# Silu through tanh, and every reciprocal root as a power on GpSimd

### Which function is being tuned?

```python
def rmsnorm(x, g):
    return x * lax.rsqrt(jnp.mean(x * x, axis=-1, keepdims=True) + EPS) * g

def trunk_layer(x, c, pos, past, w):
    sh1, sc1, g1, sh2, sc2, g2 = ada_modulation(c, w['w_ada'], w['b_ada'])
    h = rmsnorm(x, w['norm1_g']) * (1.0 + sc1) + sh1                 # 1024 wide
    u, v, c_q, c_kv, k_r = jnp.split(h @ w['w_in'], IN_SPLITS, axis=-1)  # 512, 512, 384, 256, 32
    y_a = gmlp_mix(jax.nn.gelu(u), jax.nn.gelu(v), w['w_s'], w['b_s'])
    q = (rmsnorm(c_q, q_norm_g) @ w_uq)          # 8 heads of 64 + 32, each part normed, 32 rotated
    ckv, krope = rmsnorm(c_kv, kv_norm_g), rope(rmsnorm(k_r, kr_g), pos)
    k, vv = mla_keys_values(ckv, krope, w_ukv, kn_g)   # k_nope of 64 normed in each head
    y_b = attention(q, k, vv)                    # causal by chunks of 64
    x = x + g1 * (concat(y_a, y_b) @ w['w_out'])
    h2 = rmsnorm(x, w['norm2_g']) * (1.0 + sc2) + sh2
    gate, up = jnp.split(h2 @ w['w_ffn_in'], 2, axis=-1)             # 2816 each
    x = x + g2 * ((jax.nn.silu(gate) * up) @ w['w_ffn_out'])
```

### What was edited?

Silu(x) is written as 0.5 x (1 + tanh(x / 2)). ScalarE computes tanh(x / 2), a new VectorE operation adds 1 and multiplies by the gate in PSUM, and the product with `up` follows. The factor 0.5 is folded into the gate g2 with which `w_ffn_out` is multiplied in the preparation stage. Every Sqrt on ScalarE and every reciprocal on VectorE that belongs to a norm is taken out; GpSimd adds EPS and raises to the power -0.5 in their place, and the factors of the means move into the scales of the squares. The reciprocal of the softmax sums stays. The order of the work on TensorE is unchanged.

```diff
+        def rsqrt(out, in_, sem):
+            rows, w = out.ap[0][1], out.ap[1][1]
+            e.tensor_scalar(out=out, in0=in_, scalar1=EPS, scalar2=None, op0=ALU.add).then_inc(S["g_eps"], 1)
+            n_eps[0] += 1
+            q.wait_ge(S["g_eps"], n_eps[0])
+            e.tensor_tensor(out=out, in0=out, in1=CF(0, rows, C_MH, (1, w)), op=ALU.pow).then_inc(sem, 1)
+
+        def kv_rsqrt(bufs, rows, idx):
+            F_, _, _, _, _, ost, _, _, _ = bufs
+            q.wait_ge(S["v_krd"], idx + 1)
+            st = F_(0, rows, ost, (1, 8))
+            rsqrt(st, st, S["g_krt"])
...
 # GpSimd, query and key stage, after the rotary tables of the pair
+                    q.wait_ge(S["a_cqs"], idx + 1)
+                    rsqrt(F_(0, rows, X_ST, (1, 1)), F_(0, rows, X_ST, (1, 1)), S["g_cqr"])
+                    q.wait_ge(S["a_ks"], idx + 1)
+                    rsqrt(F_(0, rows, X_ST + 24, (1, 2)), F_(0, rows, X_ST + 24, (1, 2)), S["g_krc"])
...
 # after the casts of the latent, ahead of the rotation of q
+                    q.wait_ge(S["v_qrd"], B.c4 + tt + 1)
+                    rsqrt(F_(0, rows, X_ST + 2, (1, 16)), F_(0, rows, X_ST + 2, (1, 16)), S["g_qrc"])
...
 # after the copies of the rotated key
+                for tt in pair:
+                    kv_rsqrt(tile_bufs(tt % 2), rows, 16 + B.c4 + tt)
...
 # after the memsets of attention
+            for tt in range(B.NT):
+                q.wait_ge(S["a_sq"], cum5(n, 1) - B.NT + tt + 1)
+                rsqrt(RI(0, rows, 4310 + tt, (1, 1)), RI(0, rows, 4300 + tt, (1, 1)), S["g_rt"])
+            if B.nxt:
+                for tt in range(4):
+                    q.wait_ge(S["e_sq"], 4 * n + tt + 1)
+                    rsqrt(RI(0, 128, 4330 + tt, (1, 1)), RI(0, 128, 4320 + tt, (1, 1)), S["g_ert"])
...
 # ScalarE
-        def stats(rows, xin, junk, ss, rs, sq_sem, rt_sem, cnt):
-            e.activation(out=junk, in_=xin, func=AF.Square, accum_out=ss).then_inc(sq_sem, 1)
-            q.wait_ge(sq_sem, cnt + 1)
-            e.activation(out=rs, in_=ss, func=AF.Sqrt, scale=1.0 / D, bias=eps(rows)).then_inc(rt_sem, 1)
+        def stats(xin, junk, ss, sq_sem):
+            e.activation(out=junk, in_=xin, func=AF.Square, scale=D ** -0.5, accum_out=ss).then_inc(sq_sem, 1)
...
-                    e.activation(out=F_(0, rows, X_ST, (1, 1)), in_=F_(0, rows, X_ST, (1, 1)), func=AF.Sqrt, bias=eps(rows)).then_inc(S["a_cqr"], 1)
...
-                e.activation(out=RI(0, 128, (j % 2) * 512, (1, NQ)), in_=PS[2 * (j % 2)](0, 128, 0, (1, NQ)), func=AF.Silu).then_inc(S["a_sg"], 1)
+                e.activation(out=RI(0, 128, (j % 2) * 512, (1, NQ)), in_=PS[2 * (j % 2)](0, 128, 0, (1, NQ)), func=AF.Tanh, scale=0.5).then_inc(S["a_sg"], 1)
...
 # VectorE
-                    q.wait_ge(S["a_cqr"], idx + 1)
-                    e.reciprocal(out=F_(0, rows, X_ST, (1, 1)), in_=F_(0, rows, X_ST, (1, 1))).then_inc(S["v_cqr"], 1)
...
-                e.tensor_tensor(out=RK(0, 128, j * TB, (1, NQ)), in0=PS[2 * (j % 2) + 1](0, 128, 0, (1, NQ)), in1=RI(0, 128, (j % 2) * 512, (1, NQ)),
-                                op=ALU.mult).then_inc(S["v_at"], 1)
+                sg = RI(0, 128, (j % 2) * 512, (1, NQ))
+                e.scalar_tensor_tensor(out=sg, in0=sg, scalar=1.0, in1=PS[2 * (j % 2)](0, 128, 0, (1, NQ)), op0=ALU.add, op1=ALU.mult).then_inc(S["v_sg"], 1)
+                q.wait_ge(S["v_sg"], i + 1)
+                e.tensor_tensor(out=RK(0, 128, j * TB, (1, NQ)), in0=PS[2 * (j % 2) + 1](0, 128, 0, (1, NQ)), in1=sg, op=ALU.mult).then_inc(S["v_at"], 1)
```

More of the change, by code:

```diff
@@ L82 @@
 C_GQ, C_QRG, C_KRG, C_KVG, C_KNG, C_SC, C_SEL, C_ONE = 128, 192, 224, 256, 512, 576, 640, 896
-C_EPS = 960
+C_MH = 960
 C_QRS, C_KRS, C_GQ96 = 1024, 1056, 1088
@@ L138 @@
 SEMS = """
-ldc g_const v_gq v_ws p_ws v_wst v_bs a_silu ada0 ada1 ada2 bada p_ada v_ada p_mod v_mod v_cA p_gbc a_gbc
+ldc g_eps g_const v_gq v_ws p_ws v_wst v_bs a_silu ada0 ada1 ada2 bada p_ada v_ada p_mod v_mod v_cA p_gbc a_gbc
 prl0 prl1 prcA prcV prs0 prs1 g_vones
-ld_x ld_e a_sq a_rt v_rc v_xn p_nT a_hT e_sq e_rt e_rc e_xn
+ld_x ld_e a_sq g_rt v_xn p_nT a_hT e_sq g_ert e_xn
 p_u a_u p_v a_v st_v g_vb p_mix v_ya
-ld_tab0 ld_tab1 g_tab p_cq a_cqs a_cqr v_cqr v_cqn p_cqT a_cqT p_q a_qsq v_qrd a_qrt v_qrc v_qn g_q0 g_q1 p_qT a_qT v_qT
-p_ckv a_ks a_kr v_krc v_ckv g_k0 g_k1 st_kv0 st_kv1 st_kr0 st_kr1
-ldk0 ldk1 ldk2 ldk3 g_cb p_cT v_cT p_kv a_kv v_krd a_krt v_kr2 v_kn g_kr p_kT a_kT v_kT
+ld_tab0 ld_tab1 g_tab p_cq a_cqs g_cqr v_cqn p_cqT a_cqT p_q a_qsq v_qrd g_qrc v_qn g_q0 g_q1 p_qT a_qT v_qT
+p_ckv a_ks g_krc v_ckv g_k0 g_k1 st_kv0 st_kv1 st_kr0 st_kr1
+ldk0 ldk1 ldk2 ldk3 g_cb p_cT v_cT p_kv a_kv v_krd g_krt v_kn g_kr p_kT a_kT v_kT
 p_S a_exp g_mz p_PV a_osb v_rec p_bc v_yb
-p_wo v_wo p_gu a_sg v_at p_fo v_fo st_y
+p_wo v_wo p_gu a_sg v_sg v_at p_fo v_fo st_y
 ring0 ring1 ring2 ring3
@@ L231, in id_ @@
         return CB(0, n, B_ID, (1, n))
-    def eps(rows):
-        return CF(0, rows, C_EPS, (1, 1))
     def MSB(off, n):
@@ L504, in pool_program @@
         e.memset(CF(0, 128, C_GQ96 + 1, (1, 1)), 0.0).then_inc(S["g_const"], 1)
-        e.memset(CF(0, 128, C_EPS, (1, 1)), EPS).then_inc(S["g_const"], 1)
+        e.memset(CF(0, 128, C_MH, (1, 16)), -0.5).then_inc(S["g_const"], 1)
         e.memset(CF(0, 2, C_SEL, (1, 256)), 0.0).then_inc(S["g_const"], 1)
@@ L512, in pool_program @@
         e.memset(VS(0, 128, 64, (65, 256), (1, 1)), 1.0).then_inc(S["g_vones"], 1)
+        n_eps = [0]
+        def rsqrt(out, in_, sem):
[9 more added lines that the diff above has]
+            rsqrt(st, st, S["g_krt"])
         def ckv_cast(bufs, rows, idx):
@@ L544, in pool_program @@
                         krope_copy(kv_bufs(lane), 128)
+                    for lane in range(4):
+                        kv_rsqrt(kv_bufs(lane), 128, 4 * g + lane)
+                q.wait_ge(S["a_sq"], 1)
+                rsqrt(RI(0, rows, 4310, (1, 1)), RI(0, rows, 4300, (1, 1)), S["g_rt"])
                 q.wait_ge(S["a_v"], 1)
@@ L557, in pool_program @@
                     ins.then_inc(S["g_tab"], 1)
+                for tt in pair:
+                    F_, _ = SETS[tt % 2]
+                    idx = B.c4 + tt
+                    q.wait_ge(S["a_cqs"], idx + 1)
+                    rsqrt(F_(0, rows, X_ST, (1, 1)), F_(0, rows, X_ST, (1, 1)), S["g_cqr"])
+                    q.wait_ge(S["a_ks"], idx + 1)
+                    rsqrt(F_(0, rows, X_ST + 24, (1, 2)), F_(0, rows, X_ST + 24, (1, 2)), S["g_krc"])
                 for tt in pair:
@@ L892, in act_program @@
             q.wait_ge(S["p_gbc"], i + 1)
-            e.activation(out=XB(0, 128, (b * 2 + which) * 1024 + half * 512, (1, 512)), in_=PS[4 + i % 2](0, 128, 0, (1, 512)), func=AF.Copy).then_inc(S["a_gbc"], 1)
+            e.activation(out=XB(0, 128, (b * 2 + which) * 1024 + half * 512, (1, 512)), in_=PS[4 + i % 2](0, 128, 0, (1, 512)), func=AF.Copy,
+                         scale=0.5 if which else 1.0).then_inc(S["a_gbc"], 1)
         for i, kind, k, eng, done, before, _ in PREP:
@@ L927, in kv_split @@
             q.wait_ge(S["p_kv"], idx + 1)
-            e.activation(out=F_(0, rows, osq, (1, 512)), in_=PS[ka](0, rows, 0, (1, 512)), func=AF.Square)
+            e.activation(out=F_(0, rows, osq, (1, 512)), in_=PS[ka](0, rows, 0, (1, 512)), func=AF.Square, scale=0.125)
             e.activation(out=VS(0, rows, kt * 520, (65, 8), (1, 64)), in_=PS[kb](0, rows, 0, (64, 8), (1, 64)), func=AF.Copy).then_inc(S["a_kv"], 1)
[L931 to L934, removed]
         def kv_keep(rows, idx, kt, k):
@@ L950, in act_program @@
                     for lane in range(4):
-                        kv_root(kv_bufs(lane), 128, 4 * g + lane)
-                    for lane in range(4):
                         kv_keep(128, 4 * g + lane, 4 * g + lane, 2 * lane + 1)
@@ L956, in act_program @@
                 q.wait_ge(S["v_kn"], 16)
-                stats(rows, XB(0, rows, 0, (1, D)), RK(0, rows, 0, (1, D)), RI(0, rows, 4300, (1, 1)), RI(0, rows, 4310, (1, 1)), S["a_sq"], S["a_rt"], 0)
+                stats(XB(0, rows, 0, (1, D)), RK(0, rows, 0, (1, D)), RI(0, rows, 4300, (1, 1)), S["a_sq"])
                 norm_evac(B, 0, 0)
@@ L989, in act_program @@
                 for tt in pair:
-                    idx = idx0 + tt
-                    F_, _ = SETS[tt % 2]
-                    q.wait_ge(S["a_cqs"], idx + 1)
-                    e.activation(out=F_(0, rows, X_ST, (1, 1)), in_=F_(0, rows, X_ST, (1, 1)), func=AF.Sqrt, bias=eps(rows)).then_inc(S["a_cqr"], 1)
-                    q.wait_ge(S["a_ks"], idx + 1)
-                    e.activation(out=F_(0, rows, X_ST + 24, (1, 2)), in_=F_(0, rows, X_ST + 24, (1, 2)), func=AF.Sqrt, bias=eps(rows)).then_inc(S["a_kr"], 1)
-                for tt in pair:
                     idx, b0 = idx0 + tt, 4 * (tt % 2)
@@ L1006, in act_program @@
                     q.wait_ge(S["g_q0"], idx - 1)
[L1007 to L1014, removed]
```

(43 more changed lines are left out.)

### Where does the old version spend its time?

One profiled execution on the slowest core, in us unless ns is written; L12 is line 12 of the kernel. 1 busy time (PEld: TensorE's weight loads), 2 busy tenths in 40 slices (PEclk: granted clock), 3 DMA queues, 4 the chain that ended last, 5 costly groups with the idle time before them and its releaser, 6 DMA issues.

```text
span 3743.9 us, 38273 instructions; the slowest of 8 cores (3722.7 to 3743.9 us)
## 1 busy us (share of the span) xinstructions
PE 2750.3 (73%) x11495; PEld 1102.3 (29%) x11495; DVE 874.1 (23%) x1318; ACT 1372.8 (37%) x2663; POOL 205.5 (5%) x767
## 2 busy tenths in 40 slices
PE   7300264779778967977798688968897788968898
PEld 1100142324333432333233322432243322432233
DVE  0051221331152123112311222122211321122211
ACT  0202333423252235224622373327431673227720
POOL 0000100200020010002000100011000100010000
PEclk9655566759876977797879786988798796988979
DMA  7689727215412521352035201531054101531025
GB/s 243 178 270 288 198 81 233 82 38 177 138 49 87 182 81 60 108 179 85 10 110 174 83 28 55 180 112 49 15 170 159 53 1 65 177 108 55 1 93 169
DMA packets 181587, 432.52 MB, mean 116 GB/s; under 512 B 36359, under 2 KB 69191, under 8 KB 173706
## 3 DMA queue, kind: packets, MB, share of 16 engines
q1 hardware_dynamic: 181390, 430.08, 36.2%
HBM read 376.20 MB, written 53.81 MB: 115 GB/s over the span
## 4 chain that ended last, share of the span: by engine, by line
PE 57%; DMA 12%; DVE 11%; ACT 10%; issue 7%; SPq 1%; POOL 1%; ACTq 0%; DVEq 0%; POOLq 0%
PE ps L872 17%; PE ps L859 7%; PE ps L841 6%; DVE RI L1237 6%; DMA RING<-s_ffn_out 5%; ACT RI L1040 5%; PE ps L790 4%; PE ps L816 4%; PE ps L838 3%; DMA KT<-w_ffn_in 3%; PE ps L797 2%; PE ps L617 2%; PE ps L697 2%; DMA RING<-s_win_u 2%; PE ps L734 2%
## 5 line engine op out<-in xcount | busy, mean ns | idle before, releaser
L872 PE MATMUL ps<-HT,RING 128*128 128x512 bf16 (+1 forms) x3168 | 672.0, 369 | 54.9 <-ACT HT L921 29.7
L1040 ACT ACTIVATE RI<-ps 128x512 bf16<-128x512 f32 (+3 forms) x1176 | 581.2, 559 | 207.9 <-PE ps L790 180.7
L816 PE MATMUL ps<-RI,VS 128*65 128x512 bf16 (+4 forms) x1288 | 479.9, 390 | 56.1 <-ACT RI L1040 45.9
L790 PE MATMUL ps<-RK,KT 96*128 96x512 bf16 (+4 forms) x1288 | 478.5, 394 | 6.0 <-DVE KT L1154 6.0
L859 PE MATMUL ps<-RING,RK 128*128 128x512 bf16 (+1 forms) x1452 | 385.8, 400 | 86.8 <-DMA RING<-s_ffn_out 77.3
L872 PEld LDWEIGHTS ps<-HT,RING 128*128 128x128 bf16 x3168 | 296.7, 102 | 413.9 <-issue 92.8
L1237 DVE RECIPROCAL RI<-RI 1x512 f32<-1x512 f32 (+1 forms) x72 | 218.4, 3033 | 526.4 <-ACT RI L1051 525.9
L1069 ACT ACTIVATE RI<-ps 128x512 f32<-128x512 f32 (+1 forms) x198 | 109.9, 556 | 509.8 <-PE ps L872 509.3
L1258 DVE TENSOR_TENSOR RK<-ps,RI 128x512 bf16<-128x512 f32 (+1 forms) x198 | 126.6, 640 | 676.2 <-ACT RI L1069 676.2
L816 PEld LDWEIGHTS ps<-RI,VS 128*65 128x65 bf16 (+1 forms) x1288 | 147.6, 124 | 426.1 <-issue 417.0
L841 PE MATMUL ps<-RING,RK 64*128 64x512 bf16 (+1 forms) x528 | 237.2, 628 | 0.0
(11 more groups left out here) (200 smaller groups left out, 2455.5 us busy)
## 6 DMA issues: line engine op xcount, KB each, us to landing
RING<-s_ffn_in SPq DMA_DIRECT2D x198, 512.0 KB, 3.7
RING<-s_ffn_out SPq DMA_DIRECT2D x374, 256.0 KB, 4.1
KT<-w_ada SPq DMA_DIRECT2D x16, 1536.0 KB, 8.7
KT<-w_ffn_in SPq DMA_DIRECT2D x8, 2816.0 KB, 24.2
XB<-x_p SPq DMA_DIRECT2D x9, 2048.0 KB, 8.9
RI<-x_p SPq DMA_DIRECT2D x32, 512.0 KB, 3.6
y_p<-XB SPq DMA_DIRECT2D x32, 512.0 KB, 2.9
KT<-w_ffn_out SPq DMA_DIRECT2D x11, 1024.0 KB, 8.0
```

The lines of the kernel that those rows point to most:

```text
L790: ins = e.matmul(PS[u % 4](0, rk, s_ * NQ + c0, (1, NQ - c0)), lhsT=KT(0, 96, h * SEQ + kt * 128, (1, rk)), rhs=RK(0, 96, h * TB + c0, (1, ...
L816: ins = e.matmul(PS[4 + h % 2](0, 65, c0, (1, NQ - c0)), lhsT=VS(0, rk, kt * 520 + h * 65, (1, 65)), rhs=RIb(0, rk, pb + s_ * NQ + c0, (1, ...
L872: ins = e.matmul(PS[k](0, 128, 0, (1, NQ)), lhsT=RING(0, 128, base + kc * 256 + part * 128, (1, 128)), rhs=HT(0, 128, kc * TB, (1, NQ)), s ...
L1040: e.activation(out=RIb(0, rk, ((B.u0 + u) % 4) * 512 + c0, (1, ncol)), in_=PS[k](0, rk, c0, (1, ncol)), func=AF.Exp, scale=SCALE).then_inc ...
```

### How fast was the old version?

| | |
|---|---|
| three timed runs | 3748.21, 3818.86 and 3838.01 us |
| profiled execution | 3745.43 us, span 3743.9 us |
| busy share of the span | PE 73%, ACT 37%, DVE 23%, POOL 5% |
| mean granted clock of PE, all cores | 0.778 to 0.782 |
| chain that ended last, by engine | PE 57%, DMA 12%, DVE 11%, ACT 10%, issue 7%, POOL 1% |
| table loads ahead of the root and of Silu, L913 and L1069 | 41 each, 52.6 us each, mean 1283 ns |
| table loads ahead of L962 (gelu), L993 (root) and L1040 (exp) | 9 each, 11.5 us each |
| L1258, gate times up on VectorE | 198, mean 640 ns |
| block 3, query and key stage at 1347 to 1388 us | first pair of tiles up to about 1380 us, from there the second |
| last block, 3347 to 3362 us and 3362 to 3420 us | granted clock 0.66 and 0.79 |
| last block, 3550 to 3600 us (output projection) and 3600 to 3744 us (feed-forward) | granted clock 0.50 and 0.93 |

### Faster or slower?

The edit cost 1.9% of the run time.

The kernel after takes 3822.62 us (median of four runs, 3822.05 to 3825.02). Two of the four runs of the kernel before (3818.86 and 3838.01 us) are slow ones that the ratio leaves out, which is why the plain medians (3785.73 against 3822.62) lie closer together than the ratio says. The kernel after is 1.0194 times as long as the one before, with a 95% interval of 1.0169 to 1.0218: slower by about 73 us. The interval lies on both sides of 2%.

A forecast was written before the change was run, and what follows sets the result against it. Of three places changed, only the query and key chain was taken to hold up TensorE; 4.3 us a block, 34 over eight, plus some 4 elsewhere, gave 38 off the profiled 3745: forecast 3710 us, range 3668 to 3785.

The forecast's parts named there:

- the price of a power on GpSimd: Query and key stage: a power was taken to cost what a product of 16 columns does, about 0.22 us.
- The rival: GpSimd power costs 1.5 us or more, taking back 5 us in each of 17 pairs: about 3785; 0.07 for over 2% slower.
- the cache tiles: Cache stage: together with the short block, forecast to save some 4 us in all.
- The gain ahead of the query latent: Query and key stage: TensorE's 3.96 us wait shrinks, saving about 3.5 us in a block's first pair, 2.2 in the second.
- the 5.3 of the sum: Query and key stage, per block: gains of 3.5, 2.2 and 1.0 us less a loss of 1.4.
- The query norm: Query and key stage: forecast to gain about 0.5 us a pair of tiles.
- The key norm: Query and key stage: forecast to lose about 0.7 us a pair, its power standing behind GpSimd's copies of the rotated key.
- The table loads in the feed-forward part: Feed-forward stage: some 82 of 113 loads go, saving almost nothing because they sit in ScalarE's idle time.
- The added VectorE product: Feed-forward stage: about 0.64 us, hidden except after a block's last tile, where it delays the down projection some 0.8 us.
- The norm after the output projection: Output projection stage: forecast to lose about 0.2 us a block.

### Why was the prediction wrong?

The forecast was 1% faster, 3710 us with 3668 to 3785; the kernel became 1.9% slower.

**The main cause: a power on GpSimd is slow, by the column, and stands in series in a chain.** The forecast priced it like a product over 16 columns, 0.22 us. It measured 0.57 us over one column, 0.71 over two, 1.66 over eight and 2.93 over sixteen. With the power alone replaced by a product of the same shape, every hop and place kept, the kernel took 3660.6 us where the change took 3822.6: 162 us (155 by the ratios), more than the whole loss of 73. The step that failed is this one term of the sum, the price of a power on GpSimd. In each pair of tiles of the query and key stage two powers over 16 columns (each 2.71 us longer than a product) and two over 8 (1.46 us longer) follow one another, 8.3 us, and in block 5, with two pairs, the stage took 16.6 us longer with powers than with products (62.3 against 45.6). With only the powers over 16 columns replaced, the stage lost 10 us a block and the kernel stood level with the one before (ratio 0.9989).

**The rival was named, but kept out of the forecast.** The strongest way to the other side was put as a power of 1.5 us or more, four in a pair, for 3785 us. Its own numbers give a little more: 5 us in each of 17 pairs on top of 3707 are 3792. The mechanism was the one that came. Its size was about right for a power over 8 columns (1.66 us) and low by half for one over 16 (2.93 us), and it left out the cache tiles, which I had counted as a small gain: they lost 12.4 us, with four powers over 8 columns in series for each group of four tiles (57.2 to 69.6 us in all). The rival had no chance of its own; 0.07 was the chance of slower by over 2%, and the measured 1.9% has 2% inside its interval. The profile before had no power on GpSimd in any row, so a price taken from another operation of the same shape was an assumption, and the sum rested on it.

**The gain ahead of the query latent was right, and a little low.** I expected that GpSimd would do the first tile while TensorE works on the second, and 3.5 us less in a first pair. The wait of 3.96 us vanished; the transposes began 6.80 us into the pair of block 3 instead of 11.28, 4.5 us earlier. It was all given back within the pair: 5.2 us ahead at the key and value matmuls, 1.1 us behind at the transposes of k, 2.1 us behind at its end.

**With a cheap power the forecast was in the right direction and half the size.** It gave 38 us less; with products in place of powers the kernel was 83 us faster than the one before (0.0221 of 3746). The query and key stage of block 5 took 45.6 us where the kernel before took 55.3, so 9.7 us less instead of the 5.3 of the sum. The query norm, forecast as a gain of 0.5 us a pair, gave that in the first pair of block 3 (5.02 against 5.57 us from the key and value matmuls to the transposes of q). The key norm, forecast as a loss of 0.7 us a pair, lost 0.9 between the transposes of q and those of k (3.05 against 2.16 us). So what was short was the rest: the first transposes of block 3 came 4.6 us earlier in the first pair and 3.9 in the second (9.43 to 5.53 us after its first matmul), where 3.5 and 2.2 had been forecast, and the granted clock was 0.80 in the stage against 0.72. The cache stage gained 5.2 us.

**The table loads in the feed-forward part were worth little, as forecast.** The forecast put 82 loads there at almost nothing. The gate matmuls of a tile kept their pace of 4.3 us with and without loads. With only the roots left out of the kernel before, and 83 of 111 loads gone with them, the kernel gained 23 us (14 to 32), some fifth of the loads' 106 us: 20 us of it in the query and key stage in the mean of all cores, although nine of the loads stood there, and some 9 in the feed-forward part, where 64 did; the first stretch of the program, which varies from run to run, was longer. In block 3 the wait behind the load in the query and key stage fell by 1.44 us. The Trainium skill ("ScalarE: Activation LUTs", What ACT_TABLE_LOAD costs) puts a switch at about 1283 ns for the load and 2.66 us with a drain. The load agrees to the nanosecond; the 1.44 us by which the wait fell is nearer to the load alone, and the measurement decides here: before the root in block 3 the load starts at 1360.14 and the root at 1361.44, right behind its 1.28 us. That no load stands between exp and tanh in the kernel after agrees with what the same page says under Table sets, that these two share a set.

**The added VectorE product was right where it was forecast.** It was said to hide except after the last column tile, at 0.8 us a block. The wait there rose from 0.83 to 1.62 us. With tanh and the product alone, the roots as before, the kernel measured 1.0048 (1.0015 to 1.0081), 6 to 30 us slower. The waits of the down projections for VectorE grew by 11 us in that kernel and by about 6 in the kernel after; whether the rest of the middle value, 7 of 18 us, is real stays open.

**The norm after the output projection** was forecast to lose 0.2 us a block. That stage went from 53.6 to 54.0 us, and stood at 53.6 with products in place of powers, so this small loss is the power's too.

### What carries over to other kernels?

Before an operation moves to another engine, find its own price there at its own width. A product of the same shape says nothing of a power: here 0.22 and 2.93 us. Where no row has the price, it is the most uncertain term of the sum, and the chances should say so; counting how often it stands in series on the chain gives most of its cost at once.

Idle share invites such a move, but it is the chain that decides. GpSimd was busy for 5% of the span and had room for 258 us of powers. When products took their place its work fell by 216 us, and the time by 162. The half of the move that let one tile's root run beside the other tile's matmuls paid; the wide powers, back to back on one engine, did not. A kernel with the narrow roots on GpSimd and the wide ones left on ScalarE was not run.

Count a table load where TensorE waits for it, not on the list of ScalarE. 111 loads looked like 142 us, and the 83 of them that went with the root were worth 23.

### What was not expected of the hardware?

- The power on GpSimd grows by 0.158 us a column, and costs the same on 64 partitions as on 128 (2.928 and 2.932 us over 16 columns), while a product there takes 0.192 us over one column and 0.218 over 16. From 128 to 256 columns a product grows from 0.452 to 0.717 us, 0.0021 us a column, and the power's step is some 75 times that. The Trainium skill ("GPSIMD Engine Reference", 3.1 Elementwise) describes a loop in software over the elements, at about 2.6 cycles an element for a two-input operation; at the 1.2 GHz that it calculates with, that is an estimate of 0.0022 us a column, and the product agrees.
- Between the kernel after and the same kernel with products the granted clock of the query and key stage (block 5) rose from 0.72 to 0.80 of full, and of the cache stage from 0.70 to 0.83. TensorE was busy for 31.7 and 30.6 us in the one stage, for 37.9 and 31.6 in the other, and stood still for less time. That the shorter gaps are the reason is likely but not shown, as the values that it multiplied differed too.
- With tanh in place of Silu and the roots still on ScalarE, the loads ahead of gelu fell from 9 to 1, so the table that served tanh there also served gelu. In the kernel after, where exp comes before tanh, gelu has its 9 loads.
